# Hybrid attention layer on 8 cores: the root of the first tile ahead of its panel, projections issued in halves, a reordered load queue, a fourth panel place

## The chip, the cores and the metric

The kernel runs on 8 cores of one Trainium2 chip as one launch. The metric is the device time of the slowest core in microseconds. The view names the engines PE (TensorE, PEld for its weight loads), DVE (VectorE), ACT (ScalarE), POOL (GpSimd) and SP (SyncE, which issues all DMAs here).

## The reference

One layer on x of 2048 rows by 1024: h = RMSNorm(x); one projection z = h W_in + b gives everything else: queries, keys, values and gates of two branches, forget logits, and two merge gates.

```python
ya = swa_sink_attention(qa, ka, va, sinks, rel_bias) * silu(ga)   # 8 heads, 2 kv heads, banded, T5 bias
yb = forgetting_attention(qf, kf, vf, log_sigmoid(fz)) * silu(gf) # 8 heads, causal, logits + c_t - c_s
merged = sigmoid(ma) * (ya @ w_branch_a) + sigmoid(mb) * (yb @ w_branch_b)
x + rms_norm(merged @ w_out, g_post)
```

## The kernel before

Each core owns two blocks of 128 query rows (one early, one late, so that the causal work is even) and computes keys and values of all 16 blocks itself. To keep fp32 accuracy, each fp32 operand is held as two fp16 parts, high and low, and a product is three matmuls: high x high, high x low, low x high. Making such a pair is a **split**: ScalarE (or POOL for panels in `pool_hi`) casts the high part, VectorE (or POOL) subtracts to get the low part.

`Schedule` writes one list of steps by hand. Every engine walks the same list in its own queue and does its share of each step, so an engine is always in the order of the list, and a wait holds up whatever stands behind it on that engine. SP also walks it for the DMAs. The steps are:

- `columns`, `ss`, `root`, `norm`, `hilo` for a piece of x: squares, sum of squares by a matmul, square root and reciprocal, scaling, split. For later pieces `sq` squares rows loaded in natural order, and `ss` (L1482) is a matmul with a diagonal (L1265) of the inverse roots. Pieces 0 and 1 are the core's own tiles; pieces 2 to 8 have two tiles, 1 MB each.
- `split` of a weight panel of 512 KB: panels v0 to v3 and k0 to k3 stay; all others (query, ka, va, 8 gate, 16 merge gate, 8 branch panels) pass through a ring of `RING` = 3 places of split weights, `w_ring`. A cast waits until the job that used the place has ended. The output panels `wout` have their own room. Splits run ahead of the jobs by a fixed lead (`split_ahead`).
- `job`: one projection into a PSUM bank, 24 matmuls (L1516 for values, L1523 for the rest, L1496 for the branch products, of 128x256 mostly), and `evac`, its evacuation. The first jobs run as passes (`high`, `low_h`, rest; L1533, L1536).
- attention by heads, in an interleaving given by `ORDER`: `S` scores (L1587, L1598), `bias` (L1359), `max`, `exp`, `T` transposes (L1646), `pt`/`pt_lo` (L1124, L1395), `PV` (L1623, L1625), then `YT`, `y`, `y_hi`, `y_lo` for a pair of heads (L1651, L1419 to L1427, L1136). Gate and merge gate jobs fill TensorE's waits.
- the tail: for d in 0..7 branch job d (TensorE), products and merge (L1225, L1230), cast (L1095), low part (L1232), splits of branch panel d+3 and output panel d+2 (L1061, L1240), and `out` d-2 (L1661). At the end row sums, roots and the last scaling (L1143, L1438, L1444).

The split of weights is L1061 on ScalarE, L1240 on VectorE, L918 on POOL. The evacuation of job ka is L1003 and L1203, that of va L1210, L1089 and L1213. Loads: `load_x` (L749, L750, L755), `load_rows` (L761), `load_w` (L771), `load_w_out` (L778), `rel` (L798), x_own and the output gain (L841, L842). SP issues at the start: x0 with the constants behind it, w0, w1, x1, offsets, w2, w3, w4, rows 2, w5, rows 3, rel; then with the steps piece 2, w6, piece 3, w7, rows 4 and 5, w8. At the last bias of the last head it issues output panels 0 to 3, x_own and the gain, before the load of branch panel 0.

`rel` (the relative position table) feeds one matmul, which is in TensorE's queue between `ss` of piece 2 and the first key job:

```python
elif st[0] == "rel":
    pe.wait_ge(rel_loaded, 16)
    pe.matmul(sc[0][0:H, 0:NREL], rel[:, 0:H], rel[:, H:H + NREL], start=True, stop=True).then_inc(rel_mm, 1)
```

A job waits for its bank to be evacuated (`bank_free`): four banks are used in turn up to the last va job and again for the branch jobs, two in between. So gate job (1, 0) waits for va 1.

## Time and profile before

| | us |
|---|---|
| median of 3 runs | 392.81 |
| all runs | 392.80, 392.81, 394.83 |
| profiled execution | 395.53 |
| its span on core 3, the slowest | 393.8 |
| spans of cores 0 to 7 | 390.6, 392.6, 391.3, 393.8, 390.5, 391.6, 391.9, 390.0 |
| PE, DVE, ACT, POOL busy on core 3 | 367.6, 260.2, 210.7, 88.5 |

The profile shows one execution, on the slowest core unless a core is named. A line in it is: start, duration, engine, line of the kernel, operation, written tile <- read tiles, shapes, count, and in brackets the idle time before it with what released it. Matmuls are pipelined, so successive ones overlap; 24 of them in a row take 2.62 us.

### The profile page before, as it was taken

Reading aid. Unit: us, or ns where it says so; the run is one execution under the profiler, and the core shown is the slowest. Engines: PE = TensorE matmul, PEld = TensorE weight load, DVE = VectorE, ACT = ScalarE, POOL = GpSimd, SP = SyncE. Lnnn points to the kernel's source line nnn. Section 1 sums busy time; section 2 is a strip of 40 time slices with the busy share of each in tenths; the row PEclk is TensorE's granted clock in tenths of the full one; section 3 lists DMA queues with packets and bytes.
Section 4 is the critical chain, followed back from the end, with each engine's and each line's share of the span. In section 5 each row is a group of like instructions: output and inputs, shape, how many; then the busy total and the mean of one; then the engine's idle time right before and its main releaser. Section 6 shows DMA issues by size and latency. Waiting matters only on the chain.

```text
span 393.8 us, 8162 instructions; the slowest of 8 cores (390.0 to 393.8 us)
## 1 busy us (share of the span) xinstructions
PE 367.6 (93%) x3101; PEld 284.3 (72%) x3101; DVE 260.2 (66%) x658; ACT 210.7 (54%) x447; POOL 88.5 (22%) x101
## 2 busy tenths in 40 slices
PE   1599799999999999999999899999999999899994
PEld 1478588556886468874588778888898888786651
DVE  2866866338463635453327477998899898677775
ACT  3575662725553453523335365676687668374623
POOL 3388300400431130402020014412222212100000
PEclk9999899999999999999999999999999999999998
DMA  7998976251246131110130545876755538857002
GB/s 178 309 331 270 251 252 218 55 213 55 105 163 226 43 109 54 55 55 0 37 45 13 151 123 209 240 205 192 215 153 176 178 92 263 277 188 284 7 0 107
DMA packets 18063, 59.99 MB, mean 152 GB/s; under 512 B 1994, under 2 KB 3434, under 8 KB 18026
## 3 DMA queue, kind: packets, MB, share of 16 engines
q1 hardware_dynamic: 18026, 59.48, 48.2%
q8 instruction: 25, 0.41, 0.5%
q14 instruction: 12, 0.10, 0.1%
HBM read 58.19 MB, written 1.28 MB: 151 GB/s over the span
## 4 chain that ended last, share of the span: by engine, by line
PE 70%; DMA 10%; DVE 9%; ACT 5%; issue 3%; SPq 2%; POOL 1%; DVEq 0%
PE bank L1523 33%; PE bank L1516 19%; DMA w_stage<-w_p 8%; PE bank L1496 5%; PE bank L1661 4%; PE bank L1598 3%; PE bank L1646 3%; DMA x_stage<-x_tiles 3%; DVE w_ring L1240 2%; DVE scores_odd L1359 1%; DVE probs_t L1395 1%; PE bank L1623 1%; ACT w_ring L1061 1%; PE bank L1482 1%; PE bank L1625 1%
## 5 line engine op out<-in xcount | busy, mean ns | idle before, releaser
L1523 PE MATMUL bank<-h_own,w_ring 128*128 128x256 f16 (+1 forms) x792 | 93.0, 274 | 1.6 <-issue 1.6
L1523 PEld LDWEIGHTS bank<-h_own,w_ring 128*128 128x128 f16 x792 | 76.3, 98 | 12.5 <-issue 1.7
L1516 PE MATMUL bank<-wv,h_chunks 128*128 128x260 f16 x672 | 78.3, 277 | 0.2 <-DVE h_chunks L1303 0.2
L1516 PEld LDWEIGHTS bank<-wv,h_chunks 128*128 128x128 f16 x672 | 66.4, 99 | 11.0 <-issue 0.4
L1523 PE MATMUL bank<-h_chunks,wk 128*128 128x512 f16 (+1 forms) x384 | 74.1, 352 | 0.0
L1523 PEld LDWEIGHTS bank<-h_chunks,wk 128*128 128x128 f16 x384 | 37.5, 98 | 33.9
L1240 DVE SCALAR_TENSOR_TENSOR w_ring<-w_stage,w_ring 128x1024 f16<-128x1024 f32 x42 | 51.7, 1231 | 7.4 <-ACT w_ring L1061 6.1
L1182 DVE SCALAR_TENSOR_TENSOR keys<-bank,bias,keys 64x512 f16<-64x512 f32 (+1 forms) x40 | 25.7, 643 | 45.4 <-ACT keys L988 44.9
L988 ACT ACTIVATE keys<-bank,bias 64x512 f16<-64x512 f32 (+1 forms) x40 | 23.8, 596 | 46.2 <-PE bank L1523 45.9
L918 POOL TENSOR_SCALAR w_ring<-w_stage 128x1024 f16<-128x1024 f32 x19 | 20.8, 1095 | 87.3 <-PE bank L1523 82.5
L1124 ACT ACTIVATE probs_t<-bank 128x512 f16<-128x512 f32 x40 | 23.6, 589 | 24.9 <-PE bank L1646 24.9
L981 ACT ACTIVATE values<-bank 128x256 f16<-128x256 f32 x32 | 12.2, 381 | 31.8 <-PE bank L1516 31.6
L1395 DVE SCALAR_TENSOR_TENSOR probs_t<-bank,probs_t 128x512 f16<-128x512 f32 x40 | 26.9, 683 | 2.9 <-ACT probs_t L1124 2.9
L897 POOL TENSOR_TENSOR h_chunks<-x_stage,h_chunks 128x2048 f16<-128x2048 f32 x5 | 20.4, 4073 | 34.1 <-ACT h_chunks L1081 34.1
L1289 DVE SCALAR_TENSOR_TENSOR x_stage<-x_stage,data,bank 128x256 f32<-128x256 f32 (+1 forms) x64 | 24.7, 457 | 0.1
L1061 ACT ACTIVATE w_ring<-w_stage 128x1024 f16<-128x1024 f32 x23 | 24.2, 1053 | 0.7 <-DMA w_stage<-w_p 0.4
L1170 DVE SCALAR_TENSOR_TENSOR forget_z<-bank,data 128x4 f32<-128x4 f32 x32 | 5.2, 163 | 29.0 <-ACT values L981 28.7
L1496 PE MATMUL bank<-y_t,w_ring 128*128 128x256 f16 x192 | 21.9, 273 | 0.6 <-DVE y_t L1427 0.6
L1598 PE MATMUL bank<-keys,q 128*128 128x128 f16 (+3 forms) x112 | 21.6, 296 | 0.4 <-DVE peak L1359 0.3
L906 POOL COPY q<-q 64x256 f16<-64x256 f16 x16 | 6.3, 395 | 68.5 <-ACT q L995 41.8
L1661 PE MATMUL bank<-w_out,merged 128*128 128x512 f16 x96 | 21.7, 379 | 0.0
L1496 PEld LDWEIGHTS bank<-y_t,w_ring 128*128 128x128 f16 x192 | 18.7, 98 | 4.1 <-ACT merge_gates L1017 0.8
(174 smaller groups left out, 558.9 us busy)
## 6 DMA issues: line engine op xcount, KB each, us to landing
w_stage<-w_p SPq DMA_DIRECT2D x44, 512.0 KB, 4.7
x_stage<-x_tiles SPq DMA_DIRECT2D x16, 512.0 KB, 6.0
c_row<-forget_c SPq DMA_DIRECT2D x8, 576.0 KB, 4.5
x_rows_early<-x_natural SPq DMA_DIRECT2D x8, 512.0 KB, 7.0
w_out_stage<-w_p SPq DMA_DIRECT2D x8, 512.0 KB, 5.9
x_rows<-x_natural SPq DMA_DIRECT2D x7, 512.0 KB, 8.0
c_row<-forget_c SPq DMA_DIRECT2D x8, 448.0 KB, 4.5
w_stage_early<-w_v SPq DMA_DIRECT2D x2, 520.0 KB, 9.0
```

Of the source, the lines that this page charges most:

```text
L988: ins = act.activation(k_st[rows, 2 * i + odd, cols], src[rows, 0:cols.stop - cols.start], ACT.Identity, bias=bias(b32, "kf", i, rows))
L1061: act.activation(w_parts(panel)[0], w_in_stage(panel), ACT.Copy, scale=SC_W).then_inc(w_hi, 1)
L1124: act.activation(pt[:, v % RING, 0, 0:n], tp[t % 2][:, 0:n], ACT.Copy, scale=SC_P).then_inc(pt_hi, 1)
L1182: ins = dve.scalar_tensor_tensor(out=k_st[other, 2 * i + odd, cols], in0=src[rows, 0:cols.stop - cols.start], scalar=bias(b32, "kf", i, ro ...
L1240: dve.scalar_tensor_tensor(out=w_parts(panel)[1], in0=w_in_stage(panel), scalar=SC_W, in1=w_parts(panel)[0], op0=ALU.mult, op1=ALU.subtrac ...
L1289: dve.scalar_tensor_tensor(out=x_k, in0=x_k, scalar=data[:, D_G + k:D_G + k + 1], in1=inverse, op0=ALU.mult, op1=ALU.mult).then_inc(normed ...
L1395: dve.scalar_tensor_tensor(out=pt[:, v % RING, 1, 0:n], in0=tp[t % 2][:, 0:n], scalar=SC_P, in1=pt[:, v % RING, 0, 0:n], op0=ALU.mult, op1 ...
L1496: ins = pe.matmul(dst[:, br * OWN:(br + 1) * OWN], w[a][:, br * PAIRS + k, :], y_t[:, b, br, k, :], start=i == 0, stop=i == len(todo) - 1)
L1516: ins = pe.matmul(dst[:, 0:2 * VP], h_of(c, a)[:, k, t * P:(t + 1) * P], wv16[:, b, k, 2 * g * VP:2 * (g + 1) * VP], **flags)
L1523: ins = pe.matmul(dst[:, 0:n_cols], w[a][:, k, :], h_of(c, b)[:, k, 0:n_cols], **flags)
L1598: ins = pe.matmul(to, q16[:, 1, part, h, cols], k_st[:, h, s0 * P:(s0 + b - a) * P], start=part == 0, stop=part == 1 and not mask)
L1661: ins = pe.matmul(out_bank[t][half][:, :], m16[:, a, k, t * P:(t + 1) * P], w_out16[:, k, b, half * D // 2:(half + 1) * D // 2], start=k = ...
```

## The change

The order of steps at the start is changed: the sum of squares and root of tile 0 come before the split of v0, the split of v1 comes behind the split of the tile, and a first job is a list of passes of its own (`PASSES`), two of which may be done panel by panel. x0 is loaded without the constants, which have a DMA of their own into `data` (L749, L750 and the copy L870 go). Piece 2, w6 and w7 are issued ahead of `rel`, piece 3 behind rows 4 and 5. The ring has a fourth place, `w_spare`, in the memory of `x_rows`, from the last square on, and places go to the panel whose place was freed first. There is no split behind job ka but one ahead of it, and one split moves behind the second bias of head 0. Towards the end of attention, jobs are issued in two parts (`first`, then `job`): the first half of merge gate job (0, 7) ahead of the last PV, the first half of (1, 7) ahead of the last YT, and 18 of 24 matmuls of branch job 0 ahead of the last y. Only two output panels are loaded ahead of branch panel 0; panels 2 and 3 are loaded at the splits of panels 0 and 1, x_own and the gain at the split of panel 2. The last outputs and the last steps of VectorE are in another order.

```diff
-FIRST_JOBS = [("v", 0, 0), ("v", 1, 0), ("v", 0, 1), ("v", 1, 1)] + [("k", 0, j) for j in range(4)]
+PASSES = {("v", 0, 0): [(0, 0, 0), (0, 0, 1), (1, 0, None), (0, 1, 0), (0, 1, 1)],
+          ("v", 1, 0): [(0, 0, None), (0, 1, None), (1, 0, None)],
+          ("v", 0, 1): [(0, 0, 0), (0, 0, 1), (1, 0, None), (0, 1, 0), (0, 1, 1)],
+          ("v", 1, 1): [(0, 0, None), (1, 0, None), (0, 1, None)]}
+PASSES.update({("k", 0, j): [(0, 0, None), (1, 0, None), (0, 1, None)] for j in range(4)})
...
-        def own_jobs(n):
-            for _ in range(n):
+        def own_jobs(n, split_later=0):
+            for i in range(n):
                 p = todo.pop(0)
                 for j in [("va", t) for t in range(3)] if p[0] == "va" else [p]:
                     job(j)
                 if p[0] == "gate":
                     add(("gated", p))
 
-                split_ahead()
+                if p[0] != "ka" and i < n - split_later:
+                    split_ahead()
...
-        split(("v", 0))
         job(("ss", 0))
         add(("root", 0))
-        split(("v", 1))
+        split(("v", 0))
         add(("norm", 0))
         add(("lo", ("v", 0)))
         add(("hilo", 0))
-        add(("high", ("v", 0, 0)))
-        add(("low_h", ("v", 0, 0)))
+        split(("v", 1))
+        for _ in range(3):
+            add(("pass", ("v", 0, 0)))
...
-                if c == 1 and i in (0, 4):
+                if c == 1 and i in (1, 4):
...
-        own_jobs(2 + FILL_FIRST)
+        split_ahead()
+        own_jobs(2 + FILL_FIRST, split_later=1)
...
+                            add(("job", last[1]))
                             self.jobs.append(todo.pop(0))
-                            add(("job", j))
+                            add(("first", last[2]))
+                        elif kind == "y":
+                            self.jobs.append(todo.pop(0))
+                            add(("job", last[2]))
+                            add(("first", ("br", 0)))
...
+                    if (kind, h, g) == ("PV", H - 1, SWA):
+                        add(("first", last[1]))
                     add((kind, h, g))
+                    if (kind, h, g) == ("bias", 0, 1):
+                        split_ahead()
...
+        last_square = max(i for i, st in enumerate(self.steps) if st[0] == "sq")
+        self.place_of, self.freed_by, taken = {}, {}, {r: None for r in range(RING)}
+        for p in self.ring:
+            if RING not in taken and self.steps.index(("split", p)) > last_square:
+                taken[RING] = None
+            r = min(taken, key=lambda q: -1 if taken[q] is None else taken[q])
+            self.place_of[p], self.freed_by[p] = r, taken[r]
+            taken[r] = self.job_no[("va", 2) if p[0] == "va" else p]
+        self.tiles_squared = sum(st[0] == "sq" for st in self.steps)
...
+    w_spare = place("w_spare", [P, 2, KT, P], F16, [spare_at])
...
+        def wait_place(eng, panel):
+
+            if panel in plan.ring and plan.freed_by[panel] is not None:
+                eng.wait_ge(projected, plan.freed_by[panel] + 1)
+            elif panel in plan.ring and plan.place_of[panel] == RING:
+                eng.wait_ge(squared, plan.tiles_squared)
...
             load_x(0)
+            sp.dma_start(data[:, :], data_c).then_inc(consts_loaded, 16)
...
+            load_x(2)
+            load_w(6)
+            load_w(7)
             sp.dma_start(rel[:, :], rel_c).then_inc(rel_loaded, 16)
...
+                        if st[1][1] < WST_OUT // 2:
+                            load_w_out(st[1][1] + WST_OUT // 2)
+                        if st[1][1] == WST_OUT // 2:
+                            sp.dma_start(x_nat[:, :, :], x_own.rearrange("(t p) d -> p t d", p=P)).then_inc(tail_loaded, 16)
+                            sp.dma_start(g_row[:, :], g_post).then_inc(tail_loaded, 16)
                         load_w_out(st[1][1] + WST_OUT)
-                    elif st[0] == "split" and plan.stage_no[st[1]] + WST >= EARLY:
+                    elif st[0] == "split" and plan.stage_no[st[1]] + WST >= 8:
                         load_w(plan.stage_no[st[1]] + WST)
-                    elif st[0] == "hilo" and st[1] + 2 < len(PIECES):
+                    elif st[0] == "hilo" and 4 <= st[1] + 2 < len(PIECES):
                         load_x(st[1] + 2)
                     elif st[0] == "sq":
                         load_rows(tiles_before(st[1]) + st[2] + 2)
+                        if st == ("sq", 2, 1):
+                            load_x(3)
                     elif st[0] == "band_load":
 
...
-                        for k in range(WST_OUT):
+                        for k in range(WST_OUT // 2):
                             load_w_out(k)
-                        sp.dma_start(x_nat[:, :, :], x_own.rearrange("(t p) d -> p t d", p=P)).then_inc(tail_loaded, 16)
-                        sp.dma_start(g_row[:, :], g_post).then_inc(tail_loaded, 16)
...
+            pool.wait_ge(consts_loaded, 16)
             pool.wait_ge(x_loaded[0], 16)
             pool.wait_ge(half_loaded, 16)
             pool.tensor_tensor(x_gain[:, 0, :, :], xs[:, 0, 0, :, :],
-                               xf[:, KT * P + D_G:KT * P + D_G + KT].unsqueeze(2).to_broadcast([P, KT, P]), ALU.mult
+                               data[:, D_G:D_G + KT].unsqueeze(2).to_broadcast([P, KT, P]), ALU.mult
                                ).then_inc(x_gained, 1)
-            pool.tensor_copy(data[:, :], xf[:, KT * P:KT * P + ND]).then_inc(prepared, 1)
-            pool.wait_ge(prepared, 4)
             pool.tensor_scalar(b32[:, :], data[:, D_B:D_B + NBC + P], SC_W, 1.0, ALU.mult, ALU.mult).then_inc(prepared, 1)
...
+            times_gain(0, 0)
+            times_gain(0, 1)
+            inverse_root(0)
+            plus_x(0, 0)
+            times_gain(1, 0)
+            plus_x(0, 1)
+            times_gain(1, 1)
+            inverse_root(1)
+            plus_x(1, 0)
+            plus_x(1, 1)
...
+                    todo = [(k, br, a, b) for k in range(PAIRS) for br in range(2) for a, b in ((0, 0), (0, 1), (1, 0))]
+                    at = begun.get(j, 0)
+                    end = len(todo) if to_end else (PAIRS - 1) * 6
+                    pe.wait_ge(y_lo_done, PAIRS if to_end else PAIRS - 1)
+                    for i in range(at, end):
+                        k, br, a, b = todo[i]
+                        ins = pe.matmul(dst[:, br * OWN:(br + 1) * OWN], w[a][:, br * PAIRS + k, :], y_t[:, b, br, k, :],
+                                        start=i == 0, stop=i == len(todo) - 1)
+                    begun[j] = end
+                    if to_end:
+                        ins.then_inc(projected, 1)
...
+                at, end = begun.get(j, 0), len(todo) if to_end else len(todo) // 2
+                begun[j] = end
+                for i in range(at, end):
+                    k, a, b = todo[i]
...
+            def first_pass(j, last):
+
+                a, b, i = passes[j].pop(0)
+                panels = [("v", 2 * j[2] + n) for n in ((0, 1) if i is None else (i,))] if j[0] == "v" else [("k", j[2])]
+                if (a, b) == (0, 0):
+                    bank_free(j)
+                    pe.wait_ge(h_hi_first, 2 * (j[1] + 1) if j[0] == "v" else 2 * EARLY_X)
+                    pe.wait_ge(w_hi, max(plan.act_hi.index(q) for q in panels) + 1)
+                elif a:
+                    pe.wait_ge(h_lo_first, j[1] + 1 if j[0] == "v" else EARLY_X)
+                else:
+                    for q in panels:
+                        wait_split(pe, q)
                 dst = job_bank(j)
                 for k in range(KT):
-                    flags = dict(start=start and k == 0, stop=stop and k == KT - 1)
+                    flags = dict(start=(a, b) == (0, 0) and not i and k == 0, stop=last and k == KT - 1)
...
+                elif st == ("out", KT - 2):
+                    result(KT - 2, 0)
+                    result(KT - 1, 0)
+                    for half in range(2):
+                        result(KT - 2, 1, (half,))
+                        result(KT - 1, 1, (half,))
...
```

## Rows read from the trace of the kernel before

**Rows 1.** Spans and granted clock by core; the slowest core.

```profile
core 3: 393.8 us, clock 0.992
```

**Rows 2.** Busy time of each engine in a stretch; the columns stand in the first line.

```profile
core 3: us, PE busy (x) PEld busy (x) DVE busy (x) ACT busy (x) POOL busy (x), PEclk, DMA share, GB/s
103.00:173.00 70.00, 70.00 (x539) 52.92 (x537) 33.74 (x82) 31.66 (x53) 16.16 (x13) 1.00 0.31 106
```

**Rows 3.** Waits of TensorE over the span: total, times, longest.

```profile
PE bank L1472 <- DVE x_sums L1248: 8.0, 2, 6.0
...
PE bank L1482 <- DVE diagonal L1265: 1.9, 1, 1.9
PE bank L1523 <- issue: 1.6, 1, 1.6
PE bank L1623 <- DVE probs_t L1395: 1.1, 1, 1.1
...
PE bank L1598 <- DVE peak L1359: 0.3, 1, 0.3
```

**Rows 4.** Stretch 22 to 30 us; then issue and time to landing of w6 and w7.

```profile
22.00:30.00 8.00, 7.99 (x66) 6.35 (x67) 4.71 (x14) 5.96 (x11) 6.98 (x5) 1.00 1.00 331
...
10.39 0.58 SPq L771 DMA_DIRECT2D w_stage<-w_p  x1
...
DMA to landing us min/median/max: 17.6/17.6/17.6
...
16.63 0.64 SPq L771 DMA_DIRECT2D w_stage<-w_p  x1
...
DMA to landing us min/median/max: 16.8/16.8/16.8
```

**Rows 5.** Timeline 28 to 46 us: matmul of rel, key jobs, sum of squares of piece 3.

```profile
28.73 0.70 PE L1679 MATMUL bank<-rel 32*8 32x320 f32 x2
...
29.37 10.65 PE L1536 MATMUL bank<-h_own,wk 128*128 128x256 f16 x96
...
44.87 0.67 PE L1482 MATMUL bank<-diagonal,ones 128*128 128x256 f32 x2 [1.88 <-DVE diagonal L1265]
```

**Rows 6.** The stretch behind that wait on core 3, columns as in rows 2.

```profile
45.00:50.00 5.00, 5.00 (x29) 3.65 (x30) 4.95 (x13) 0.62 (x2) 0.00 (x0) 0.66 0.99 299
```

**Rows 7.** Timeline at 222 us: VectorE's low part of gate panel (0, 0).

```profile
222.43 1.23 DVE L1240 SCALAR_TENSOR_TENSOR w_ring<-w_stage,w_ring 128x1024 f16<-128x1024 f32 x1
```

**Rows 8.** Timeline, TensorE: start of the branch jobs on cores 0, 1 and 3.

```profile
342.95 1.25 PE L1496 MATMUL bank<-y_t,w_ring 128*128 128x256 f16 x10 [0.23 <-DVE y_t L1427]
...
345.02 1.14 PE L1496 MATMUL bank<-y_t,w_ring 128*128 128x256 f16 x9 [1.29 <-DVE y_t L1427]
...
346.16 1.03 PE L1496 MATMUL bank<-y_t,w_ring 128*128 128x256 f16 x8 [0.58 <-DVE y_t L1427]
```

**Rows 9.** Timeline of the tail: split of wout2, products, the last weight load's wait.

```profile
353.86 1.04 ACT L1061 ACTIVATE w_out<-w_out_stage 128x1024 f16<-128x1024 f32 x1
...
355.13 1.22 DVE L1240 SCALAR_TENSOR_TENSOR w_out<-w_out_stage,w_out 128x1024 f16<-128x1024 f32 x1
...
356.26 0.75 DVE L1225 SCALAR_TENSOR_TENSOR branch_products<-merge_gates,bank 128x256 f32<-128x256 f32 x2
...
375.90 0.74 DVE L1225 SCALAR_TENSOR_TENSOR branch_products<-merge_gates,bank 128x256 f32<-128x256 f32 x2
...
383.94 3.58 PEld L1661 LDWEIGHTS bank<-w_out,merged 128*128 128x128 f16 x18 [0.32 <-issue]
```

**Rows 10.** Panel issues; landing of output panels issued at 350.3, 351.5, 323.7, 324.5 to 325.0.

```profile
327.48 22.04 SPq L771 DMA_DIRECT2D w_stage<-w_p  x6
...
DMA to landing us min/median/max: 5.3/5.3/5.3
...
DMA to landing us min/median/max: 6.5/6.5/6.5
...
DMA to landing us min/median/max: 4.7/4.7/4.7
...
DMA to landing us min/median/max: 7.8/8.9/10.0
```

**Rows 11.** Low part of y_t on VectorE: shortest, median, longest ns.

```profile
L1427 DVE TENSOR_TENSOR y_t<-y_gated,y_t x3: 681/692/1477, 319.4 to 345.3; 128x512 f16<-128x512 f32 x3
```

More of the change, by code:

```diff
@@ L116 @@
 ND = D_SINK + H
+assert ND <= 2 * P
 Q_PEN, Q_NSEL, Q_SEL = 0, 2 * NSEG, 4 * NSEG
@@ L240, in __init__ @@
         split(("v", 3))
-        add(("high", ("v", 0, 1)))
-        add(("low_h", ("v", 0, 1)))
+        for _ in range(3):
+            add(("pass", ("v", 0, 1)))
         add(("norm", 1))
@@ L300, in __init__ @@
                     continue
-                if kind in ("job", "evac", "split"):
+                if kind in ("first", "job", "evac", "split"):
                     if g < FILL[h]:
                         j = own[own.index(("gate", 1, 0)) + FILL_FIRST + FILL_EARLY + sum(FILL[:h]) + g]
-                        if kind == "job":
+                        if kind == "first":
+                            add(("first", j))
+                        elif kind == "job":
                             self.jobs.append(todo.pop(0))
@@ L319, in __init__ @@
                             split_ahead()
-                        for j in {"YT": last[1:2], "y": last[2:3]}.get(kind, []):
+                            add(("job", last[1]))
                             self.jobs.append(todo.pop(0))
-                            add(("job", j))
+                            add(("first", last[2]))
[3 more added lines that the diff above has]
+                            add(("first", ("br", 0)))
                     if h % 2:
@@ L703, in w_parts @@
                 return [w_out16[:, panel[1], part, :].rearrange("p (k n) -> p k n", n=P) for part in range(2)]
-            return [w_ring[:, plan.ring[panel] % RING, part, :, :] for part in range(2)]
+            if plan.place_of[panel] == RING:
+                return [w_spare[:, part, :, :] for part in range(2)]
+            return [w_ring[:, plan.place_of[panel], part, :, :] for part in range(2)]
+        def wait_place(eng, panel):
[3 more added lines that the diff above has]
+                eng.wait_ge(squared, plan.tiles_squared)
         def panel_of(job):
@@ L1054, in _ @@
                         act.wait_ge(*loaded_w(n))
-                    if panel in plan.ring and plan.ring[panel] >= RING:
-                        act.wait_ge(projected, plan.ring_job[plan.ring[panel] - RING] + 1)
-                    elif panel[0] == "wout":
+                    wait_place(act, panel)
+                    if panel[0] == "wout":
                         act.wait_ge(valued, NG * H)
@@ L1488, in project @@
                     panel = ("k", j[2]) if j[0] == "k" else panel_of(j)
-                    wait_split(pe, panel)
+                    if j not in begun:
+                        wait_split(pe, panel)
                     w = w_parts(panel)
                 if j[0] == "br":
-                    pe.wait_ge(y_lo_done, PAIRS)
-                    for br in range(2):
-                        todo = parts(PAIRS)
-                        for i, (k, a, b) in enumerate(todo):
-                            ins = pe.matmul(dst[:, br * OWN:(br + 1) * OWN], w[a][:, br * PAIRS + k, :], y_t[:, b, br, k, :],
-                                            start=i == 0, stop=i == len(todo) - 1)
-                    ins.then_inc(projected, 1)
+                    todo = [(k, br, a, b) for k in range(PAIRS) for br in range(2) for a, b in ((0, 0), (0, 1), (1, 0))]
[9 more added lines that the diff above has]
+                        ins.then_inc(projected, 1)
                     return
@@ L1653, in turn, with result @@
                 ins.then_inc(turned, 1)
-            def result(k, t):
+            def result(k, t, of_row=(0, 1)):
                 wait_split(pe, ("wout", k))
                 pe.wait_ge(merged_lo, k + 1)
-                for half in range(2):
+                for half in of_row:
                     for a, b in ((0, 0), (0, 1), (1, 0)):
@@ L1668, in _ @@
             for st in plan.steps:
-                if st[0] == "high":
-                    high_parts(st[1])
-                elif st[0] == "low_h":
-                    low_rows(st[1], False)
+                if st[0] == "pass":
+                    first_pass(st[1], False)
                 elif st == ("norm", 1):
@@ L1680, in _ @@
                               ).then_inc(rel_mm, 1)
+                elif st[0] == "first":
+                    project(st[1], to_end=False)
                 elif st[0] == "job":
@@ L1688, in _ @@
                     turn(st)
+                elif st == ("out", KT - 2):
[4 more added lines that the diff above has]
+                        result(KT - 1, 1, (half,))
                 elif st[0] == "out":
                     for t in range(2):
-                        for k in range(st[1], KT if st[1] == KT - 2 else st[1] + 1):
-                            result(k, t)
+                        result(st[1], t)
 W_ORDER = [p for p in PLAN.panels if p[0] != "v"]
```

109 lines of the change are left out of this document (42 added, 67 removed).

## The prediction

> **What bounds the kernel now.** I read the view by cores first: the slowest, core 3, has a span of 393.8 us [rows 1], and its execution took 395.53 us, against a median of 392.81 over the runs. Next, the waits of TensorE. Its busy time is 367.6 of 393.8 us, and in the stretch 103 to 173 us it is busy without a gap [rows 2], and so on to 212: there the kernel is bound by TensorE, and the other engines' idle time is worth nothing. What can be won lies in a few waits [rows 3]: 8.0 us in the first tiles' chain, 1.9 us ahead of the sum of squares of piece 3, 1.6 us ahead of the first gate job, 1.1 us before the last PV; and 0.6 us before the first branch job [rows 8]. The reader is to see that they are separate waits and add up, unless a later bound takes them back. Then I read each of the joints in the order of time.
>
> **Start, 0 to 45 us.** Putting the root of tile 0 ahead of ScalarE's cast of panel v0, the cast of v1 behind the cast of the tile, and a first pass that needs only v0, removes about 1.5 us: ScalarE's cast of h can follow VectorE's scaling at once, where it now stands behind a cast of 1.07 us that waited for its load. The chain of tile 1 follows by about 1.1 us. Splitting two passes of two jobs into halves adds 32 narrower matmuls, some 0.2 us, beside these waits. The constants' own DMA costs SyncE one more issue of about 0.4 us, and moves 32 KB more; it lands before the gain is applied, and POOL is rid of a copy of 0.35 us.
>
> But none of that reaches the end of the stage, since the load queue is reordered too. The small table `rel` is now issued behind piece 2, w6 and w7. Transfers land in the order of issue: w6, issued at 10.39, landed 17.6 us later at 28.0, and w7, issued at 16.63 behind piece 3, 16.8 us later at 33.4 [rows 4]. Without piece 3 (1 MB) between them w7 lands one panel behind w6. At the stretch's 331 GB/s [rows 4] a panel of 512 KB takes 1.6 us, so w7 lands at 29.6 and `rel` at 29.7. TensorE has the matmul of `rel` in its queue ahead of the first key job; it started at 28.73 and the key job at 29.37 [rows 5]. Everything behind it now waits until 29.7: the key jobs, 10.65 us, and one value job, 2.82 us. From the start of `rel` to where TensorE arrives at piece 3's sum of squares are 0.64 + 10.65 + 2.82 = 14.1 us, so it arrives at 43.8. That matmul started at 44.87 after 1.88 us of idleness [rows 5]. Is it ready by 43.8? Its chain hung on w7 (ScalarE's cast of k3 waited 4.1 us for the load, and the cast of piece 2, the squares of piece 3 and the root stood behind it). With w7 4 us earlier, ScalarE goes by the key jobs' ends instead; I get the diagonal at about 43.2. So TensorE goes through, and the start gives 1.0 us on core 3. The other seven cores' matmul stands between 43.4 and 44.9 and their w6 lands between 27.1 and 28.6, by which the mean gain is 0.55. **Start: -0.7**, between +0.5 (`rel` at 31) and -2.2 (`rel` in time: TensorE then waits only for piece 2's diagonal, at 27.8).
>
> On core 3 the idleness before 44.87 was followed by a stretch, 45 to 50 us, of a mean granted clock of 0.66, so mostly at 1.2 GHz [rows 6]. 48 matmuls took 6.99 us, where other cores took 5.32: 1.67 us of the profiled execution alone, as no other core shows it.
>
> **Middle joint, 212 to 235 us.** The weight split of gate (0,0) moves from behind the job ka to ahead of it. Its low part, 1.23 us on VectorE at 222.43, stood between the evacuation of ka and that of va; the first gate job needs va 1's bank and waited 1.6 us for it [rows 3, 7]. Without it va is evacuated 1.23 us earlier. Where the split goes to (217.5, behind the last keys) VectorE idles for 3.4 us. That it can be there is what the fourth place is for: with three its place would be free only after ka. The split of gate (1,2) goes behind the second bias, which removes 1.2 us from before the first; the wait of 0.3 us for the first peak [rows 3] goes. Its high part passes from ScalarE to POOL (1.04 us each), which idles. **Joint: -1.5** (-1.2 to -1.9), on every core, and TensorE is saturated behind it. What is late next is 0.3 us of va.
>
> The fourth place inside attention I cost at nothing: POOL waited 82 us for places, but VectorE waited 0.2 us for POOL in all. Bounds: -0.3, that and what hangs on it, and +1.2. In SBUF, State Buffer, section "SBUF: two separate sides", the Trainium skill says that a VectorE instruction with two SBUF inputs and a GpSimd instruction that reads SBUF lock each other out. What the rows show of it: y_t's low part took 1.48 us beside a cast on POOL, as its longest, against a median of 0.69 [rows 11]. I keep it as a rival.
>
> **End of attention, 338 to 346 us.** Halves fill the wait before the last PV: 12 matmuls of 0.109 us, 1.3 us, against 1.1. But between that PV and the turn YT stand again 24 matmuls (second half of one, first of the next), so YT stays where it was, and all of y behind it. After YT the half job and three quarters of branch 0 are 12 + 18 matmuls, 3.3 us: TensorE arrives at the last quarter as y's low part comes, and is then 1.7 to 2.0 us ahead of before. The work y to y_t isn't moved by this. It gains where branch panel 0 came late: its load stood behind four output panels, x_own and the gain, and its split, late, pushed y. Ahead of the branch job TensorE waits 0.23 us on core 0 and three like it, 0.58 on core 3 and 1.29 on core 1 [rows 8]. With two output panels ahead the panel lands in time, and all cores should have the 0.23: -0.35 on core 3, -1.06 on core 1.
>
> **Tail, 346 to 394 us.** Does TensorE's lead of 2 us count? VectorE and ScalarE run a chain of their own, begun by y's low part: splits of br1, br2, wout0, wout1, the products, merge and casts. Its period is (375.90 - 356.26)/4 = 4.91 us against TensorE's 5.21, and it doesn't wait for TensorE, as it is behind; it has caught up only at the end, where the last result needs its last low part and TensorE waits at 383.94 [rows 9]. So the lead is given back there in full, and I cost it at nothing. For the same reason, whatever delays the chain delays the end. Output panel 2 is now loaded only at the split of wout0; SyncE has waited for the split of br2 ahead of that, and issues it at about 349.5, where its group of panel issues ends [rows 10]. ScalarE wants it at 353.86, and VectorE follows with 0.23 us of slack (355.13 - 354.90) [rows 9]. The panels next to it landed after 5.3 and 6.5 us [rows 10]. With x us to land, the chain and the end move by 349.5 + x - 353.86 - 0.23 = x - 4.6, with y's 0.35 taken off where branch 0 was late. At 5.3: **+0.7**; bounds -0.4 (in time, and y earlier) and +1.9 (6.5). That also is the sum for the cores without a late branch panel; for core 1 it is 0. x_own and the gain, issued near 355 now, land 20 us before use. The other order of the last results and of VectorE's last steps gives 0: VectorE is busy from 385.7 to 391.3 with the same instructions.
>
> **Sum.** Core 3's execution: 395.53 - 1.0 - 1.67 - 1.5 + 0.7 = 392.1; it stands 2.7 above the median, 1.67 of that being the clock, which I don't count for the median. From there: 392.81 - 0.7 - 1.5 + 0.7 = 391.3 us.
>
> **Rivals.**
> 1. Output panel 2 arrives in time (x below 5), `rel` as forecast: -0.7 - 1.5 - 0.5 = 390.1. For: the first of four output panels landed in 4.7 us with nothing ahead of it [rows 10]. Against: this one goes out right behind br5. 0.22.
> 2. `rel` doesn't hold TensorE, or the lead at the end does count (the chain slides forward): -2.2 - 1.5 - 0.5, or -0.7 - 1.5 - 2.0: 388.6. Against: both the order of landing and the wait at 383.94. 0.2.
> 3. Slower: output panel 2 lands late, as the last two of four issued together did, after 7.8 and 10.0 us [rows 10]: at 8.9 the chain loses 4.3 us, all at the end: 392.81 - 2.2 + 4.3 = 394.9. It decides from x = 6.8 on. For: three 512 KB transfers in 2 us on eight cores at once. Against: the 5.3 of the panel issued at its side. 0.12.
> 4. The wait for `rel` (idle some 1.3 us, with 0.7 before it) leaves the clock at its lower level as at 45 us: +1.67: 393.0. Against: one core of eight. 0.05.
> 5. POOL's casts, freed from the job ends, run beside VectorE's two-input work: nine of 19 at 0.8 us is 7.2, of which VectorE's idle time of some 6 us in 232 to 300 hides most: +1.2, 392.5. 0.04.
> 6. The changes cancel to nothing, as va's evacuation stays behind another instruction: -0.7 + 0 + 0.7 = 392.8. 0.03.
>
> Forecast itself: 0.34, own range 390.4 to 392.6. Only 0.5% (1.96 us) can be told from no change here. Faster by more, below 390.85: rivals 1 and 2, 0.42; slower by more, above 394.77: 0.1 of rival 3 and beyond; the rest, 0.48. The range, 388.9 to 393.9, leaves out part of 2 and most of 3.
>
> **What would show it.** The matmul of `rel` starts at 29.5 to 30, with a wait for a DMA, though TensorE's first pass is at about 12 us; no wait at the sum of squares of piece 3. The gate job's wait is 0.3 us. No idleness between the last PV and branch 0, ScalarE waits about 1 us for w_out_stage near 354, TensorE waits for the merged low part at the first outputs, and from branch 0's start to the end the tail is no shorter than before. Wrong would be: `rel` at 28.7 or below (start), ScalarE's cast of wout2 without a wait, or a tail shorter by 2 us (the chain isn't the bound).

## The result, and the profile after

The changed kernel takes 398.16 us (median of 4 runs, 397.51 to 398.43) beside 392.81 us of the kernel before on the same chip: a ratio of 1.0122, with a 95% interval of 1.0098 to 1.0146. It is slower by 5.4 us, where 391.3 had been forecast, outside the range of 388.9 to 393.9. On a second chip it was 398.23 beside 393.4 (1.0137 [1.0111, 1.0163]). But for the four kernels measured where the kernel before took 407.7 us, all medians, ratios and mean spans are of executions in the fast state, in which no die runs longer than the other at a lower clock.

The view by cores of the profiled execution (397.51 us), to be held against [rows 1]:

```profile
core 2: 389.6 us, clock 0.995
core 3: 393.8 us, clock 0.989
core 4: 388.9 us, clock 0.999
core 5: 388.8 us, clock 0.997
core 6: 395.8 us, clock 0.986
```

Three cores (2, 4, 5) have a span of 388.8 to 389.6, below every core of the kernel before (390.0 to 393.8). The time is set by core 6, and in other runs by others: 396.7 on core 1, 396.6 on core 0, 396.0 on core 7, each with a mean granted clock of 0.984 to 0.986. So the gains that were forecast may be there; something strikes some cores and not others, and the slowest pays. Where cores 5 and 6 part is the question. First the start, in the timeline of TensorE on core 6, to be held against [rows 5]:

```profile
27.20 0.67 PE L1536 MATMUL bank<-diagonal,ones 128*128 128x256 f32 x2 [0.77 <-DVE diagonal L1303]
29.57 1.23 PE L1726 MATMUL bank<-rel 32*8 32x320 f32 x2 [1.71 <-DMA rel<-rel]
30.74 13.36 PE L1610 MATMUL bank<-h_own,wk 128*128 128x256 f16 x96
43.93 2.82 PE L1578 MATMUL bank<-wv,h_chunks 128*128 128x260 f16 x24
46.59 0.59 PE L1536 MATMUL bank<-diagonal,ones 128*128 128x256 f32 x2
```

And the same on core 5:

```profile
29.12 0.70 PE L1726 MATMUL bank<-rel 32*8 32x320 f32 x2 [2.17 <-DMA rel<-rel]
29.76 10.65 PE L1610 MATMUL bank<-h_own,wk 128*128 128x256 f16 x96
40.25 2.82 PE L1578 MATMUL bank<-wv,h_chunks 128*128 128x260 f16 x24
42.91 0.60 PE L1536 MATMUL bank<-diagonal,ones 128*128 128x256 f32 x2
```

Both wait for the transfer of `rel`; both pass the sum of squares of piece 3 without the wait of 1.88 us in [rows 5]. But the same 96 matmuls take 10.65 us on one and 13.36 on the other. The granted clock says why; the stretch 28 to 34 us, core 6 first, then core 5 (the clock is the column ahead of the last two):

```profile
core 6: us, PE busy (x) PEld busy (x) DVE busy (x) ACT busy (x) POOL busy (x), PEclk, DMA share, GB/s
28.00:34.00 6.00, 4.43 (x18) 2.43 (x19) 3.62 (x10) 2.13 (x4) 5.83 (x5) 0.62 0.99 336
```

```profile
core 5: us, PE busy (x) PEld busy (x) DVE busy (x) ACT busy (x) POOL busy (x), PEclk, DMA share, GB/s
28.00:34.00 6.00, 4.88 (x41) 3.91 (x42) 4.05 (x11) 3.14 (x7) 5.83 (x5) 1.00 1.02 346
```

Core 6 stands at 1.2 GHz (half of the full clock) from 29.5 to 36 us, right behind its wait. Five of the eight cores show this (keys of 11.91 to 13.36 us); in the kernel before every core's keys take 10.65. At the sum of squares of piece 3 (46.59 against 42.91) core 6 is 3.7 us behind core 5.

The other place is the tail. Timeline of core 6, then the landing of the first of those four transfers, output panel 2, to be held against [rows 9, 10]:

```profile
346.20 5.40 PE L1553 MATMUL bank<-y_t,w_ring 128*128 128x256 f16 x48 [0.87 <-DVE w_ring L1278]
...
347.65 2.33 SPq L810 DMA_DIRECT2D w_out_stage<-w_p  x4
...
355.11 1.06 ACT L1099 ACTIVATE w_out<-w_out_stage 128x1024 f16<-128x1024 f32 x1 [3.06 <-DMA w_out_stage<-w_p]
356.20 1.23 DVE L1278 SCALAR_TENSOR_TENSOR w_out<-w_out_stage,w_out 128x1024 f16<-128x1024 f32 x1 [2.90 <-ACT w_out L1099]
...
359.60 4.36 PE L1710 MATMUL bank<-w_out,merged 128*128 128x512 f16 x12 [2.53 <-DVE merged L1270]
...
DMA to landing us min/median/max: 7.4/7.4/7.4
```

ScalarE waits 3.06 us for output panel 2 (1.4 to 3.1 us over the cores), VectorE waits for ScalarE, and TensorE for the merged part. SyncE now issues four output panels in a row; they landed after 7.4, 8.4, 9.5 and 11.0 us. And the 12 matmuls behind TensorE's wait take 4.36 us where 12 like them take 2.75: the clock again. From the second branch job to the end core 6 takes 395.8 - 346.20 = 49.6 us, core 5 (from 340.76 to 388.8) 48.0.

### The profile page after: what moved, and what is told of

The parts are those of the page before. It is cut to its first block, busy times and chain, and to the rows that moved or that the text cites. A ratio compares the mean times of both kernels' runs of the same rounds, so it can differ in the third digit from the quotient of the medians.

```text
span 395.8 us, 8229 instructions; the slowest of 8 cores (388.8 to 395.8 us)
## 1 busy us (share of the span) xinstructions
PE 370.2 (94%) x3133; PEld 286.0 (72%) x3133; DVE 260.1 (66%) x658; ACT 210.2 (53%) x446; POOL 92.8 (23%) x101
## 4 chain that ended last, share of the span: by engine, by line
PE 74%; DVE 11%; DMA 8%; issue 3%; ACT 1%; SPq 1%; POOL 0%; DVEq 0%; ACTq 0%
PE bank L1585 36%; PE bank L1578 19%; DMA rel<-rel 5%; PE bank L1710 4%; PE bank L1610 3%; DVE probs_t L1433 3%; PE bank L1553 3%; PE bank L1695 3%; PE bank L1647 2%; DMA w_out_stage<-w_p 2%; DVE scores_odd L1397 1%; DMA data<-data 1%; PE bank L1672 1%; PE bank L1582 1%; DVE w_ring L1278 1%
## 5 line engine op out<-in xcount | busy, mean ns | idle before, releaser
L1585 PE MATMUL bank<-h_own,w_ring 128*128 128x256 f16 (+1 forms) x648 | 76.6, 275 | 0.0
L1578 PE MATMUL bank<-wv,h_chunks 128*128 128x260 f16 x672 | 76.6, 274 | 0.0
L1585 PEld LDWEIGHTS bank<-h_own,w_ring 128*128 128x128 f16 x648 | 62.6, 98 | 9.3
L1278 DVE SCALAR_TENSOR_TENSOR w_ring<-w_stage,w_ring 128x1024 f16<-128x1024 f32 x34 | 42.4, 1247 | 5.2 <-ACT w_ring L1099 4.3
L1433 DVE SCALAR_TENSOR_TENSOR probs_t<-bank,probs_t 128x512 f16<-128x512 f32 x40 | 26.9, 682 | 3.6 <-ACT probs_t L1162 3.6
L1710 PE MATMUL bank<-w_out,merged 128*128 128x512 f16 x96 | 23.3, 399 | 2.6 <-DVE merged L1270 2.5
L958 POOL TENSOR_SCALAR w_ring<-w_stage 128x1024 f16<-128x1024 f32 x15 | 16.8, 1123 | 25.3 <-DMA w_stage<-w_p 14.8
L1099 ACT ACTIVATE w_ring<-w_stage 128x1024 f16<-128x1024 f32 x19 | 20.0, 1052 | 0.3
L1710 PEld LDWEIGHTS bank<-w_out,merged 128*128 128x128 f16 x96 | 9.5, 101 | 14.1 <-issue 4.7
L1608 PE MATMUL bank<-wv,h_own 128*128 128x130 f16 (+1 forms) x128 | 13.3, 267 | 4.4 <-ACT h_own L1105 4.4
```

The costliest lines, as they stand in the source:

```text
L1099: act.activation(w_parts(panel)[0], w_in_stage(panel), ACT.Copy, scale=SC_W).then_inc(w_hi, 1)
L1278: dve.scalar_tensor_tensor(out=w_parts(panel)[1], in0=w_in_stage(panel), scalar=SC_W, in1=w_parts(panel)[0], op0=ALU.mult, op1=ALU.subtrac ...
L1433: dve.scalar_tensor_tensor(out=pt[:, v % RING, 1, 0:n], in0=tp[t % 2][:, 0:n], scalar=SC_P, in1=pt[:, v % RING, 0, 0:n], op0=ALU.mult, op1 ...
L1578: ins = pe.matmul(dst[:, 0:2 * VP], h_of(c, a)[:, k, t * P:(t + 1) * P], wv16[:, b, k, 2 * g * VP:2 * (g + 1) * VP], **flags)
L1585: ins = pe.matmul(dst[:, 0:n_cols], w[a][:, k, :], h_of(c, b)[:, k, 0:n_cols], **flags)
L1710: ins = pe.matmul(out_bank[t][half][:, :], m16[:, a, k, t * P:(t + 1) * P], w_out16[:, k, b, half * D // 2:(half + 1) * D // 2], start=k = ...
```

## The experiments

Two theories, one for each place, and their rivals. **C**: the wait for `rel` lowers TensorE's clock, and that is the larger part of the start's loss; **W**: only the wait costs. **P**: output panel 2 lands late and the tail pays in full; **T**: the tail takes it elsewhere. Four edits:

```diff
 rel_ahead:     load_rows(EARLY_X + 1)
+               sp.dma_start(rel[:, :], rel_c).then_inc(rel_loaded, 16)
                load_x(2)
                load_w(6)
                load_w(7)
-               sp.dma_start(rel[:, :], rel_c).then_inc(rel_loaded, 16)
 panels_ahead:  (at the last bias, then at the splits of wout0 and wout1)
-               for k in range(WST_OUT // 2):
+               for k in range(WST_OUT):
-               if st[1][1] < WST_OUT // 2:
-                   load_w_out(st[1][1] + WST_OUT // 2)
 filled:        (before TensorE's wait for rel)
+               for _ in range(3):
+                   for k in range(KT):
+                       pe.matmul(sc[1][:, 0:2 * P], h_own[:, 0, k, 0:P], wv16[:, 0, k, 0:2 * P], start=True, stop=True)
```

`both_ahead` is `rel_ahead` with `panels_ahead`.

> The changed kernel with one edit: the transfer of the shift table rel is issued ahead of piece 2 of x and of panels 6 and 7, not behind them. Theory C (the idle time for rel lowers TensorE's clock, and the lower clock is the larger part): rel is there before it is wanted, the matmul of rel waits under 0.3 us on every core where it waited 1.1 to 2.4, no core shows a granted clock below 0.95 between 28 and 42 us, the four key jobs take 10.65 us on all cores, and the kernel is 2.5 to 4 us under the changed one (394 to 395.5). Theory W (only the wait itself costs): the dips stay, since they come from something else, and the kernel is 1.0 to 2.2 us faster (396 to 397). Theory Q (what is behind rel in the queue gets later by as much): panel 6 or 7 is late by what rel takes, a wait for it shows up between 40 and 60 us, and the time stays within 0.5 us.

> The changed kernel with one edit: the output panels 0 to 3 are loaded together at the end of the attention, as in the kernel before, and not 2 and 3 behind the first two splits. Theory P (output panel 2 lands late and the tail pays for it): ScalarE's cast of panel 2 waits under 0.5 us for its transfer where it waited 1.4 to 3.1, TensorE's wait for the merged part in the output jobs falls from 1.6-2.8 to under 0.5 us, and the time falls by 2.0 to 2.7 us (395.5 to 396.2). Rival T (the tail is bound by the chain of VectorE and ScalarE, so that the wait would be taken elsewhere): the wait for the transfer goes but TensorE waits for the casts by as much; the time falls by 0 to 0.7 us.

> Both edits of the two kernels beside it at once: rel ahead of piece 2, output panels 0 to 3 together. The losses are of two stages that share no work, so theory C with P expects the sum of the two gains, 4.5 to 6.5 us, thus 391.5 to 393.5 us, and every core between 388 and 391 where its clock is whole. If only the waits count (theories W and P), 394 to 395. If another clock dip takes the place of the first one (rival D: some core always dips somewhere), a core with a granted clock of 0.985 to 0.990 stays the slowest and the time is over 393.5.

> The changed kernel with 24 matmuls of 128 columns of weights by 256 columns put in front of TensorE's wait for rel; they write into a bank that nobody reads before it is started anew, so that the engine works while it waits for the transfer. What they take is about 24 x 0.107 us at full clock = 2.6 us, estimated from the rows of 256 columns, about as much as the wait was (1.1 to 2.4). Theory C: the transfer lands at the same time, TensorE's start of the keys is later by 0.2 to 1.5 us than in the changed kernel, but the keys take 10.65 us on every core and the time falls by 0.5 to 2.5 us. Theory W: the keys still run slow on the cores on which they did, and the time rises by 0.2 to 1.5 us.

These four ran on a chip where the kernel before took 407.7 us and nearly every core of every kernel showed a mean granted clock of 0.95 to 0.98. Medians: rel_ahead 405.8, panels_ahead 403.6, both_ahead 403.6, filled 408.1; they have no interval, and nothing is concluded from them. The waits did what was expected, but the keys were slow on every profiled core but one, in `filled` too. Core 6 of it:

```profile
27.73 3.32 PE L1727 MATMUL bank<-wv,h_own 128*128 128x256 f16 x24
30.99 0.82 PE L1729 MATMUL bank<-rel 32*8 32x320 f32 x2
31.74 12.08 PE L1610 MATMUL bank<-h_own,wk 128*128 128x256 f16 x96
```

That chip lowers the clock with no idle time before it, so it tells nothing between C and W, and C's "no core below 0.95" failed there: `rel_ahead` shows 0.86 to 0.92 in 20 to 40 us on all cores. They were run again on another chip, with the changed kernel beside them. It is the one that this text calls the second chip; the expectations below call the one at 407.7 us so.

> The changed kernel itself, unedited, as the foot of the comparison: the four kernels before this one ran on a chip on which every core of every kernel, the kernel before included, showed a granted clock of 0.95 to 0.98 and on which the changed kernel had not been run. If this chip is like the first one: 397.5 to 398.5 us beside 392.8 of the kernel before. If it is like the second one: 1.2% over the kernel before if the loss is of the change (theories C, W, P), less or none if every core dips in the start anyway and only the wait itself is added (then 0.3 to 0.8%).

> The changed kernel with the transfer of rel issued ahead of piece 2 of x, the same kernel as rel_ahead, now beside the changed kernel on one chip. On the second chip the wait for rel was gone (the matmul of rel at 27.2 to 27.9 us behind its predecessor without a wait, 28.5 to 30.9 with one) and the start of panel 0's value job was 0.8 to 3.9 us sooner than with rel behind. Theory C on a chip with a whole clock: no core under 0.95 between 28 and 42 us and 2.5 to 4 us off the changed kernel. Theory W: 1.0 to 2.2 us off. On a chip that lowers every core's clock in this stage anyway, both expect 1.5 to 3 us.

> The same kernel as both_ahead: rel ahead of piece 2, and output panels 0 to 3 loaded together. Against rel_ahead_2 it differs by the output panels alone: theory P expects 2.0 to 2.7 us less than rel_ahead_2, theory T 0 to 0.7 us less. Against the kernel before: 1.0% under it where it was 407.7 on the second chip and this 403.6; here 0.5 to 1.3% under it (theories C and P; the joint's and the start's gain are then left over), or within 0.5% (rival D: a clock dip elsewhere takes the rest).

> The same kernel as filled: 24 matmuls into a bank nobody reads, in front of the wait for rel. They took 3.3 us on the second chip, so rel's matmul came at 30.3 to 31.0 us, about 1 to 1.5 us later than the transfer lets it. On that chip the keys were slow with and without them. On a chip with a whole clock theory C expects keys of 10.65 us on every core and a time 0 to 2 us under the changed kernel, theory W keys of up to 13.4 us on some cores and a time 1.0 to 1.5 us over it.

There, beside 393.4 us of the kernel before:

| kernel | us, median | ratio, 95% | keys at 10.65 us on | spans |
|---|---|---|---|---|
| changed (after_again) | 398.23 | 1.0137 [1.0111, 1.0163] | 2 of 8 cores | 390.0 to 395.7 |
| filled_2 | 394.95 | 1.0034 [1.0007, 1.0061] | 8 | 390.0 to 393.7 |
| rel_ahead_2 | 393.3 | 0.9998 [0.9980, 1.0017] | 8 | 388.4 to 391.3 |
| both_ahead_2 | 389.77 | 0.9924 [0.9894, 0.9953] | 8 | 386.3 to 387.6 |

(Spans are those of the eight cores in the profiled execution.)

**Start.** Core 7 of `filled_2`, TensorE, the core whose keys start last:

```profile
27.95 2.78 PE L1727 MATMUL bank<-wv,h_own 128*128 128x256 f16 x24
30.66 0.70 PE L1729 MATMUL bank<-rel 32*8 32x320 f32 x2
31.30 10.65 PE L1610 MATMUL bank<-h_own,wk 128*128 128x256 f16 x96
```

24 useless matmuls in the place of the idle time. The keys start 0.7 us later on average than in the changed kernel (30.43 against 29.74, over the eight cores), and yet the kernel is 3.3 us faster (394.95 against 398.23). Nothing else differs: so C holds and W falls. It is the idle TensorE that brings the lower clock, and the clock's part is more than the wait's own. The executions behind these medians say the same. Counting each core of each execution, the mean granted clock was 0.990 or lower in 13 of 32 cases in the changed kernel, in 1 of 80 in `filled_2` and in none of 112 in the kernel before. The size was above C's own ranges in both kernels: 0 to 2 us had been expected of `filled_2`, 2.5 to 4 of `rel_ahead_2`, which gives 4.9.

The Trainium skill, TensorE: Matmul & The Clock Gate, Part 1, section on HAM oscillation, describes a kernel whose waits for a DMA between groups of matmuls send the engine back to its lower clock, group after group. The trace agrees in kind: of 16 cores in two profiled executions of the changed kernel, 11 run at 1.2 GHz behind waits of 1.6 to 2.5 us; the other five, with waits of 1.1 to 2.5 us, do not.

With `rel` in front (its landing took 13.3 to 14.3 us from its issue, against 17.2 to 18.7 in the changed kernel) the wait itself is gone too, another 1.65 us. Theory Q of `rel_ahead`, that what stands behind `rel` gets later by as much, falls: panel 7 landed at 28.9 us in the mean of the cores, against 28.7 in the changed kernel. Part of the gain comes back as a wait of 0.6 to 1.4 us for the diagonal of piece 3, on seven of eight cores. Core 1 of `rel_ahead_2`:

```profile
26.70 0.70 PE L1726 MATMUL bank<-rel 32*8 32x320 f32 x2
27.34 10.65 PE L1610 MATMUL bank<-h_own,wk 128*128 128x256 f16 x96
37.83 2.82 PE L1578 MATMUL bank<-wv,h_chunks 128*128 128x260 f16 x24
41.66 0.67 PE L1536 MATMUL bank<-diagonal,ones 128*128 128x256 f32 x2 [1.01 <-DVE diagonal L1303]
```

**Tail.** The same core of `rel_ahead_2`, ScalarE and TensorE, keeps the loss of the tail:

```profile
349.79 1.06 ACT L1099 ACTIVATE w_out<-w_out_stage 128x1024 f16<-128x1024 f32 x1 [3.12 <-DMA w_out_stage<-w_p]
...
354.28 4.44 PE L1710 MATMUL bank<-w_out,merged 128*128 128x512 f16 x12 [2.59 <-DVE merged L1270]
```

and core 1 of `both_ahead_2` has neither wait nor slow matmuls:

```profile
347.36 1.04 ACT L1097 ACTIVATE w_out<-w_out_stage 128x1024 f16<-128x1024 f32 x1
...
352.32 2.75 PE L1708 MATMUL bank<-w_out,merged 128*128 128x512 f16 x12
```

The two kernels differ by the output panels alone, and by 3.5 us: P holds, T falls. In mean span it is 2.5 us, as P had it (2.0 to 2.7); the time gains more, as the wait in the tail lowers the clock on some cores too (0.96 in 345 to 384 us on cores 1 and 3, whose 12 matmuls take 4.44 us). `both_ahead_2` beats both kernels, and rival D (a dip elsewhere takes the place of the first) falls: no core of it has a mean clock under 0.995.

What the parts of the change bring was asked by undoing one at a time in `both_ahead`, and by the load order of the start alone in the kernel before:

```diff
 no_halves:   no steps ("first", ...); the jobs are issued whole
 no_joint:    own_jobs(2 + FILL_FIRST), without split_ahead() ahead of it and behind ("bias", 0, 1),
              and with the split behind job ka again
 no_fourth:
-            if RING not in taken and self.steps.index(("split", p)) > last_square:
-                taken[RING] = None
 before_queue_behind (kernel before):
                load_rows(EARLY_X + 1)
+               load_x(2)
+               load_w(6)
+               load_w(7)
                sp.dma_start(rel[:, :], rel_c).then_inc(rel_loaded, 16)
              (and piece 3 behind rows 4 and 5, as in the change)
```

> both_ahead (389.8 us, 0.9924 of the kernel before) with one part of the change undone: the last projections of the attention and panel 0 of the branches are issued whole, not in halves with the high part ahead. The prediction gave the halves a gain of 1.1 us of waits in the attention and at most 1.1 more on the branches. Theory H (they fill waits on the path): 390.8 to 392.0 us, with the waits of 1.1 and 0.3 us of the kernel before back at the end of the attention. Rival G (the lead is given back: in the changed kernel TensorE already waits 0.87 us for the low part of the second branch panel): 389.6 to 390.3 us, and that wait gone or smaller.

> both_ahead with one part undone: the splits of the joint (between the loop over the chunks and the attention) are back in the order of the kernel before, so that the low part of the gate panel is made behind the projections of the forget gate. Forecast J (by the wait of 1.9 us in the kernel before, of which 0.3 was to stay): the wait for w_ring at the joint is back at 1.2 to 1.9 us and the time is 391.0 to 391.7. Rival L (the lead of TensorE there is used up later by waits in the attention): 389.7 to 390.4.

> both_ahead with the fourth panel place taken away, so that ScalarE and POOL cast a panel only once one of three places is free. Forecast N (the place costs nothing, what it gives is slack that the casts don't need): 389.5 to 390.1 us. Rival S (it is what lets the splits ahead of the joint and of the attention's halves start in time): waits for w_ring of 0.5 to 2 us at the joint or in heads 13 to 15, 390.3 to 392.

> The kernel before with one thing of the change alone: the load queue of the start, piece 2 of x and panels 6 and 7 issued ahead of rel. Theory C (the order of the queue alone makes the loss of the start): the matmul of rel, which runs at 28.7 us there without a wait, waits 0.5 to 1.9 us for its transfer, on some cores the granted clock is under 0.95 between 28 and 42 us with keys of 12.3 to 13.4 us, and the time is 1.5 to 4 us over the kernel before (394.5 to 397). Rival M (it takes the earlier start of the changed kernel to make rel late): no wait over 0.3 us, no dip, and the time within 1 us of the kernel before.

A third chip, where the kernel before took 393.75 us. The mean of the span over cores and runs can be held across chips more safely, as it was 390.5 us for the kernel before here and 390.4 on the second chip.

| kernel | us, median | ratio, 95% | mean span |
|---|---|---|---|
| both_ahead_2 (second chip) | 389.8 | 0.9924 [0.9894, 0.9953] | 387.2 |
| no_halves | 390.0 | 0.9898 [0.9856, 0.9940] | 387.0 |
| no_joint | 392.3 | 0.9959 [0.9925, 0.9992] | 389.3 |
| no_fourth | 391.1 | 0.9925 [0.9902, 0.9949] | 388.3 |
| before_queue_behind | 393.5 | 0.9988 [0.9962, 1.0014] | 390.1 |

**Halves: nothing.** `no_halves` on core 0, waits of TensorE (the line on probs_t of 1.1 is the wait of [rows 3] that the halves fill), then its branch jobs:

```profile
PE bank L1666 <- DVE probs_t L1427: 1.1, 1, 1.1
```

```profile
339.32 2.78 PE L1547 MATMUL bank<-y_t,w_spare 128*128 128x256 f16 x24 [0.23 <-DVE y_t L1459]
341.94 5.40 PE L1547 MATMUL bank<-y_t,w_ring 128*128 128x256 f16 x48
347.18 2.75 PE L1704 MATMUL bank<-w_out,merged 128*128 128x512 f16 x12
```

The wait of 1.1 us is back and the 0.87 for the second branch panel's low part is gone. The second branch job starts at 341.94, the first output job at 347.18; on core 0 of `both_ahead_2` they start at 341.62 and 347.12. Rival G holds: the lead is given back.

**Joint: both of its halves are needed.** The first gate job on core 0, waits in `no_joint`, `no_fourth` and `both_ahead_2`:

```profile
220.43 2.78 PE L1580 MATMUL bank<-h_own,w_spare 128*128 128x256 f16 x24 [1.57 <-issue]
```

```profile
219.21 5.40 PE L1581 MATMUL bank<-h_own,w_ring 128*128 128x256 f16 x48 [1.45 <-issue]
```

```profile
219.19 2.78 PE L1583 MATMUL bank<-h_own,w_spare 128*128 128x256 f16 x24 [0.31 <-issue]
```

Without the order of the splits the wait of [rows 3] is back, and the time is above J's range. Without the fourth place it is back as well: S holds and N falls. The two measure one gain, seen from its two halves, so they don't add. In ratio `no_fourth` can't be told from `both_ahead_2`; the wait and the mean span (1.3 us above `no_halves` on the same chip) can.

**The queue alone: no loss.** Theory C of this run had expected 1.5 to 4 us over the kernel before; it is the same (0.9988), and M's "no wait" is wrong too. Cores 4 and 0 of `before_queue_behind`:

```profile
30.19 0.70 PE L1684 MATMUL bank<-rel 32*8 32x320 f32 x2 [1.93 <-DMA rel<-rel]
30.82 12.32 PE L1541 MATMUL bank<-h_own,wk 128*128 128x256 f16 x96
...
45.64 0.60 PE L1487 MATMUL bank<-diagonal,ones 128*128 128x256 f32 x2
```

```profile
29.79 0.70 PE L1684 MATMUL bank<-rel 32*8 32x320 f32 x2
30.43 10.65 PE L1541 MATMUL bank<-h_own,wk 128*128 128x256 f16 x96
```

Five cores wait (0.8 to 1.9 us), and the three that wait 1.7 or more show 12.29 to 12.32 us for the keys; three don't wait at all, as TensorE gets there later than in the changed kernel. All are rid of the wait for piece 3's diagonal (1.9 us on core 4 of the kernel before). In the time, what is lost and what is gained cancel to within the noise. What makes the loss common in the changed kernel is its earlier start: TensorE is ready for `rel` at 26.3 to 27.9 us there and waits on all eight cores, here at 26.9 to 29.8. No run moved that start alone, so this is read from the rows.

## Why the prediction was wrong, step by step

Two terms failed, the clock at the start and the landing of output panel 2; the other steps held in kind.

- **Start, the wait**: right in kind. `rel` lands behind w7, TensorE waits (1.71 us on core 6 and up to 2.4, where about 1.3 was meant), and the sum of squares of piece 3 waits no more. Keys start at 29.05 to 30.74 us; 29.7 plus 0.64 had been forecast.
- **Start, the clock (rival 4): the step that failed.** The sum put it at nothing. Rival 4 had the mechanism and its price, 1.67 us: keys of 12.32 against 10.65 differ by just that, and 13.36 by 2.7. What failed is its chance, 0.05, for "one core of eight". In the kernel before, six cores waited 1.3 to 1.9 us for the diagonal, and one core's clock fell; the waits for `rel`, 1.1 to 2.5 us long, lowered it on 11 of 16 cores in two profiled executions. The slowest of eight sets the time, so one such core is enough. It is also worth more than a core's mean: with `filled_2` the mean span falls by 1.7 us and the time by 3.3. Measured, wait and clock together are worth 4.9 us (398.23 against 393.3). What is left of the start's gain, found as the rest of `both_ahead_2`'s 3.7 us behind the joint's 2.2, is about 1.4 us. So the start gave +3.5 where -0.7 was forecast: 4.2 us of the miss.
- **Joint**: right in its mechanism. -1.5 was forecast, and the wait is 0.3 us on all cores as said. `no_joint` is still 1.4 us under the kernel before of its chip, `both_ahead_2` 3.7 under that of its own: 2.2 us for the joint (1.4 by the ratios 0.9959 and 0.9924, whose intervals overlap, and 2.1 in mean span). Against `no_halves` on the same chip it is 2.3. So 1.5 was, if anything, too little. The text had said that the fourth place is what lets the split go there, which `no_fourth` shows; beyond that the place cost nothing that shows, and rival 5 did not come: without the place the kernel is not faster.
- **End of attention**: right that TensorE's lead is given back in full; most of it goes sooner than was said, 0.87 us at the second branch job, and none is left at the first output job.
- **Tail: the term x was mis-sized.** The formula held: on core 6 x - 4.6 is 7.4 - 4.6 = 2.8, and ScalarE waited 3.06 against 0.23 of slack; on core 0, with x = 6.0, it gives 1.4, and ScalarE waited 1.60. But x was 5.7 to 7.4 us over the cores, 6.6 in the mean, not 5.3. The 5.3 is core 3's alone [rows 10]. For the panel issued at the same place in the kernel before, the other cores' rows had 4.7 to 7.8 us, 6.35 in the mean of all eight. Three of eight cores (7.2, 7.8 and 7.6 on cores 0, 1 and 5) stood beyond the 6.8 from which rival 3, given 0.12, "decides". The tail gave +3.5 where +0.7 was forecast, part of it again the clock: 2.8 us.

The lines of the kernel before on core 1, the issue of two output panels and the landing of the first of them:

```profile
349.19 1.46 SPq L778 DMA_DIRECT2D w_out_stage<-w_p  x2
...
DMA to landing us min/median/max: 7.8/7.8/7.8
```

That four panels are issued in a row here, where there were two, is not what made the 2 us: the means, 6.35 us with two and 6.6 with four, lie 0.2 us apart, and the first of four in a row, issued earlier in the kernel before with no other load just ahead, landed after 3.6 to 4.8 us.

Together 4.2 + 2.8 - 0.7 (the joint) is 6.3 us, which is what lies between -1.5 and the measured +4.8 on the second chip. The agreement is no check, since the start's 1.4 us is a remainder and not a run: no run undid the new passes and the earlier root at the start, the constants' own DMA, or the order of the last results. Rivals 3 and 4 were also priced one at a time, 394.9 and 393.0; what came was both at once.

## What to carry to other kernels

Price a new wait of TensorE at its length and the clock behind it, on the slowest of all cores: when most cores wait, one of them is likely to pay for the clock too. Read a transfer's landing time on every core, not on the one that the page shows: here the same transfer took 4.7 to 7.8 us, and the slowest core sets the time. A small table that an engine needs early goes ahead of the large loads; here that delayed panel 7 by some 0.1 us. And when a term has a threshold ("it decides from x = 6.8 on"), what deserves the work is which side x falls on.

## What was unexpected in the hardware

The length of a wait doesn't tell whether the clock falls: in after_again core 2 waited 2.50 us for `rel` and kept 10.65 us for its keys, core 5 waited 1.60 ahead of the same matmul and took 12.30. In the tail of `rel_ahead_2` a wait of 2.16 us (core 4) left the next 12 matmuls at 2.75 us, one of 2.42 (core 3) gave 4.44. What decides between them stayed open; it wasn't tried. One chip of four was unlike the others: it held all eight cores of `both_ahead` at 0.81 to 0.83 in 50 to 60 us, with TensorE busy throughout that stretch, and there the clock's loss of the start could not be seen apart.
